# Thirteen pairs of attention score steps put side by side in TensorE's order

## The edit

In thirteen places of TensorE's list, `s`, one other piece, `s` becomes `s`, `s`, that piece. The piece is a `p` twelve times and a `g` once. No other engine's list changes. By steps (counted from 0) the pairs are, in order: 26 and 27, 35 and 36, 44 and 45 (the one with `g`), 67 and 68, 75 and 76, 77 and 78, 107 and 108, 115 and 116, 117 and 118, 127 and 128, 144 and 145, 150 and 151, 155 and 156. Pairs 44, 127 and 144 are far from the diagonal and have no bias; in pair 26 only the second step has one; in the others both do.

```diff
@@ -81,10 +81,10 @@
 ORDER = {
     "pe": (
         "iiiiiiiiiiiiiiiiiiiiivvvvqkgiiiiiiiiiiiiiiiiiiiiivvvvqkgbabaqkvvvvbaRqkvvvvbababababababababababababasCsspgssppqsspCpsspkpsspkpsspCpsspkpssp"
-        "spCpsspgsspppsspppssptspskpsspMpsspqpssppqsptspspsVpsspqpssppCsptsppsgsppsspqsspCpsspkpssptpspgssppsCpsskpsspkpsspCpspgpsspptspskpssMpsspqps"
-        "sppgpspsptspsVpsspqpsspqppssCpsstppgsspppqsspCsspkpsstppgssppsCpsskpsspkpsspCpspgpsspptspskpssMpsspqpssppgpspsptspsVpsspqpsspqppssCpsstppgsp"
-        "spcsspppssCpsscpsspstppsgpsspCsppcpsspcspsppCsspgpsspptspscpssppMspcspspgsspptspcVpccpcccctcctcmmmmmmmmmmoommoommmmmmoommoommmmmmmoommmoommm"
-        "mmoommmmmoo"),
+        "spCpsspgsspppsspppssptsspkpsspMpsspqpssppqsptssppsVpsspqpssppCsptsppssgppsspqsspCpsspkpssptpspgssppsCpsskpsspkpsspCpspgpsspptsspkpssMpsspqps"
+        "sppgpsspptsspVpsspqpsspqppssCpsstppgsspppqsspCsspkpsstppgssppsCpsskpsspkpsspCpspgpsspptsspkpssMpsspqpssppgpsspptsspVpsspqpsspqppssCpsstppgss"
+        "ppcsspppssCpsscpsspstppsgpsspCsppcpsspcsspppCsspgpsspptsspcpssppMspcssppgsspptspcVpccpcccctcctcmmmmmmmmmmoommoommmmmmoommoommmmmmmoommmoommm"
+        "mmoommmmmoo"    ),
     "act": (
         "vvkgvvkgbbkvvbklvvbbbbbbbbbbbbbeeeSgeeeeeeSkeekeeSeekeeeoooeeSgeeoooeeeeeekeeMeeeoooeeeeeeeLReoooeeeyeegeeyyeeySeeSkeeegeeeoooeeSkeekeoooeeS"
         "geeeekeeMeeeoooegeeeeeeLoooeeReeyeeygeeyySeeeeSkeegeeeoooeeSkeekeoooeeSgeeeekeeMeeeoooegeeeeeeLoooeeReeyeegeyeyeceeeySSeeceeeegoooeeeScoooee"
```

## What the kernel has to compute

```python
# x (8, 2048, 1024) f32; 4 heads, each with two score maps of head size 64, values of size 128
def reference(x, w_in, ...):
    q, k, v, g_attn, glu, g_conv, gates = jnp.split(x @ w_in[0], SPLITS, axis=-1)
    # branch A
    s_c = q_c @ k_c.T * 64 ** -0.5 + rel_bias[t5_causal_bucket(q_pos, k_pos)]   # c = 0, 1; causal
    o = (softmax(s_0) - lam * softmax(s_1)) @ v
    y_attn = (rms_norm(o) * silu(g_attn)) @ w_attn_proj
    # branch B
    a, b = jnp.split(glu, 2)
    u = layer_norm(causal_depthwise_conv(a * sigmoid(b)))                       # 31 taps
    y_conv = (silu(u) * silu(g_conv)) @ w_conv_proj + b_conv_proj
    # merge
    merged = sigmoid(gate_attn) * y_attn + sigmoid(gate_conv) * y_conv
    return layer_norm(alpha * x + merged @ w_out)
```

## The kernel as it stood

| what | value |
|---|---|
| median of 3 runs | 650.66 us (649.48 to 650.78) |
| profiled execution | 649.61 us |
| its span, slowest core | 648.1 us (cores 644.7 to 648.1 us) |
| TensorE matmuls busy | 593.0 us, 92% |
| ScalarE busy | 305.3 us, 47% |
| VectorE busy | 298.9 us, 46% |
| 200 to 350 us: TensorE / ScalarE busy | 141.77 / 118.30 us of 150 |

### Profiler output for the unedited kernel

The page is one execution under the profiler, slowest core; times in us unless marked ns, Lnnn a source line. Parts: engine busy times, 40 slices in busy tenths (PEclk is TensorE's granted clock), DMA queues, the critical chain, the costliest instruction groups (busy, mean ns, idle before and its releaser), DMA issues.

```text
span 648.1 us, 12391 instructions; the slowest of 8 cores (644.7 to 648.1 us)
## 1 busy us (share of the span) xinstructions
PE 593.0 (92%) x4223; PEld 310.2 (48%) x4282; DVE 298.9 (46%) x524; ACT 305.3 (47%) x462; POOL 214.7 (33%) x214
## 2 busy tenths in 40 slices
PE   3896999999999999899988986899999999999993
PEld 1342444454555555455544542344444444467771
DVE  1123321213666356635563676722266336634366
ACT  0221111367788778777886655322244233324442
POOL 8000000003162325222443437762222222227852
PEclk9998999999999999999999998899999999999997
DMA  8994272012301112121011434299123023112322
GB/s 110 169 154 73 62 135 36 12 51 53 77 16 40 49 37 55 43 52 43 1 40 31 73 61 97 43 165 212 36 97 131 32 66 122 74 29 82 145 90 83
DMA packets 28322, 48.27 MB, mean 74 GB/s; under 512 B 6079, under 2 KB 19812, under 8 KB 27876
## 3 DMA queue, kind: packets, MB, share of 16 engines
q0 software_dynamic: 9152, 19.93, 19.9%
q1 hardware_dynamic: 19108, 27.54, 13.8%
HBM read 50.13 MB, written 8.39 MB: 90 GB/s over the span
## 4 chain that ended last, share of the span: by engine, by line
PE 70%; DMA 8%; DVE 6%; issue 5%; POOL 4%; ACT 3%; SPq 2%; DVEq 0%; ACTq 0%; POOLq 0%
PE pd L509 43%; PE pd L673 8%; PE pd L622 8%; PE pd L564 5%; PE pd L602 5%; DMA xT<-xt 4%; DMA bcp<-b_conv_proj 2%; PE pd L592 2%; SPq L1233 1%; DMA wg<-w_gate 1%; DMA u<-upad 1%; POOL xT L1089 1%; DVE od L988 1%; ACT pT L742 1%; DVE th L825 1%
## 5 line engine op out<-in xcount | busy, mean ns | idle before, releaser
L742 ACT ACTIVATE pT<-pd 128x1024 bf16<-128x1024 f32 (+3 forms) x160 | 138.0, 901 | 37.7 <-PE pd L602 33.5
L509 PE MATMUL pd<-xT,wg 128*128 128x512 bf16 (+1 forms) x629 | 116.6, 336 | 1.5 <-DMA wg<-w_gate 0.9
L622 PE MATMUL pd<-vaug,pT 128*128 128x130 bf16 x1088 | 85.6, 221 | 2.6 <-ACT osb L751 1.7
L509 PEld LDWEIGHTS pd<-xT,wg 128*128 128x128 bf16 x640 | 62.5, 98 | 50.2 <-issue 1.4
L622 PEld LDWEIGHTS pd<-vaug,pT 128*128 128x128 bf16 x1088 | 65.2, 98 | 40.8 <-issue 31.3
L509 PE MATMUL pd<-xT,wh 128*128 128x512 bf16 x311 | 73.9, 379 | 8.3 <-DVE sga L825 3.2
L791 ACT ACTIVATE sg<-pd 128x512 f32<-128x512 f32 (+1 forms) x80 | 39.0, 508 | 87.2 <-PE pd L509 76.5
L1181 POOL TENSOR_TENSOR mergedT<-sg,sg 128x512 bf16<-128x512 f32 (+1 forms) x40 | 45.8, 1148 | 87.1 <-DVE sg L1013 87.1
L715 ACT ACTIVATE th<-pd 128x512 f32<-128x512 f32 x48 | 28.4, 599 | 75.9 <-PE pd L509 56.0
L509 PE MATMUL pd<-xT,wab 128*128 128x512 bf16 x251 | 58.1, 392 | 5.1 <-DVE vaug L891 4.7
L673 PE MATMUL pd<-wout,mergedT 128*128 128x512 bf16 x249 | 55.7, 379 | 0.5 <-POOL mergedT L1181 0.2
(11 more groups left out here) (121 smaller groups left out, 739.0 us busy)
## 6 DMA issues: line engine op xcount, KB each, us to landing
xres<-x SPq DMA_DIRECT2D x16, 512.0 KB, 3.5
y<-hres SPq DMA_DIRECT2D x14, 512.0 KB, 2.6
u<-upad SPq DMA_DIRECT2D x192, 33.8 KB, 1.9
wg<-w_gate POOLq DMA_DIRECT2D x8, 512.0 KB, 14.3
wh<-w_head POOLq DMA_DIRECT2D x3, 768.0 KB, 9.0
u<-upad SPq DMA_DIRECT2D x64, 33.7 KB, 1.9
xT<-xt POOLq DMA_DIRECT2D x8, 256.0 KB, 16.1
wab<-w_ab POOLq DMA_DIRECT2D x4, 512.0 KB, 16.7
```

What stands on the lines that cost most here:

```text
L509: ins = e.matmul(out, left(c), right(c), start=(c == 0), stop=(c == n - 1))
L622: ins = e.matmul(ps[own][:, col:col + 130], pT[i % 4][:, c, (rr - r) * 128:(rr - r + 1) * 128], vaug[:, j, h, :], start=(j == 0 and first) ...
L742: e.activation(out=pT[i % 4][:, :, 0:ncol], in_=src[:, :, 0:ncol], func=AF.Exp, scale=SCALE).then_inc(signals["exp"], 1)
```

## Forecast, written ahead of the run

The prediction took TensorE, nearly always busy from 200 to 385 us, as the limit. Waits lose 1.7 us, 0.4 us is gained, later slack absorbs some: +0.7 us, giving 651.4 us, range 649.7 to 653.0 us.

## Measured

New time over old: 1.0039, so close to no change.

The changed kernel took 653.2 us (median of 6 runs) against 650.4 us for the kernel before in the same set of runs. The ratio is 1.0039, with a 95% interval of 1.0025 to 1.0053, so it is slower by about 2.5 us (1.6 to 3.4 us).

A forecast was written before the change was run, and what follows sets the result against it.

The forecast's parts named there:

- TensorE sets the time in this stretch, so what is lost there reaches the end: From 200 to 385 us TensorE is nearly always busy with only short waits, so time saved or lost mostly reaches the end.
- slack later on: Behind the changed places, slack absorbs some of the 1.7 us lost against 0.4 us gained, leaving +0.7 us.
- Handovers (from one piece of TensorE to the next) save time: At the thirteen merges: about 0.1 us saved per far merge, 0.2 us per near one, about 2 us for thirteen.
- The second step's wait holds back the first step's scores: At 107 and 108, a 0.57 us wait for an exponential delays both steps' scores: about 0.4 us net lost, 67 the same.
- The other places, read off the exponentials of the old trace: Pairs 75 and 115 lose 0.15 us each, 77 and 117 about 0.3 each; 26, 35, 150, 155 near zero.
- Gains at places without a wait: Pair 44 gains 0.3 us; 127 and 144 gain 0.1 us, which is then swallowed.
- The two far merges in front of waits for VectorE: Pairs 127 and 144: their gain of 0.1 us is swallowed by the waits for VectorE behind them.
- The strongest case for a faster kernel: ScalarE slack on most cores keeps waits under 0.2 us, handover savings win: 649.3 us; faster by over 0.2% given 0.17.

## Looking back

### Why the prediction had the mechanism right and its size too small

The main cause of the slowdown: in a merged pair both steps' bias matmuls are issued first, the second one's wait for the exponential of two steps earlier, and TensorE takes its instructions in order, so the first step's scores are held back behind it, too. In the changed kernel these waits came to 4.0 us in 10 places, against 0.7 us in one place before, and TensorE's pieces drifted by 2.9 us. With bias and scores issued step by step and everything else as in the changed kernel, the list is back at one wait of 0.7 us, the drift was 0.5 us, and the kernel took 651.01 us instead of 653.2 us (1.0008 of the kernel before instead of 1.0039). With the exponentials ahead of the places cut to a quarter in both orders, the nine new waits were gone and the new order was 1.7 to 1.8 us ahead of the old one in the traces. A wait costs more than the idle time listed for it (that time is counted from the modelled end of the matmul ahead): in the pair at steps 107 and 108 the stretch from the first bias matmul to the projection took 2.05 us (2.27 us less the missing record) against 1.43 us with short exponentials, 0.62 us for a listed 0.47 us. Over the nine places the waits cost about 4.5 us, not 3.3 us, and the cheaper handovers there gave back 1.5 us of it. The Trainium skill ("TensorE: Matmul & The Clock Gate", part 3, "The mechanism") says that matmuls start and end in program order, and that only weight loads are pulled ahead; the trace agrees: the scores of step 107, whose banks were free, started only after a bias matmul of step 108 that had idled 0.47 us for its bank.

Point by point (a place is named by the first step of its pair):

- **TensorE sets the time in this stretch, so what is lost there reaches the end.** Right. The drift grew by 2.9 to 3.1 us on all eight cores up to 386 us, and the measured time moved by 2.5 us (1.6 to 3.4). The forecast sum, 1.7 us lost less 0.4 us gained, was cut from +1.3 to +0.7 us for slack later on. That cut was wrong: behind the changed places nothing was given back on average. Waits for VectorE farther on moved along with TensorE: the one ahead of the last transposition is 0.61 us in both traces.
- **Handovers (from one piece of TensorE to the next) save time.** Right. The traces with short exponentials give 0.15 to 0.2 us for most merges. At one place, 35, the saving is 0: the product moved behind the pair stands next to another product, and the two held TensorE for 1.12 us in a row, where they held it for 2 x 0.47 us apart. At 75 two in a row took 0.92 us, and the saving stayed. With bias and scores issued step by step the two at 35 took 0.92 us as well; what makes them take 1.12 us stays open. The prediction had said "about 2 us" for thirteen; it was 1.7 to 1.8 us.
- **The second step's wait holds back the first step's scores.** Right, and the main cause. The two places worked out from rows, 67 and 107, were forecast at 0.4 us each and lost 0.39 and 0.42 us. Some luck is in this: the exponential's end was read as half of a row of four (2.11 us after its start, where two took 1.94 us), and the 0.14 us from that end to the bias matmul were left out; the two errors nearly cancel.
- **The other places, read off the exponentials of the old trace.** This is the term that was mis-sized. Pairs 75 and 115 were put at 0.15 us each and lost 0.29; 77 and 117 at 0.3 and lost 0.47; 35, 150 and 26 at nothing and lost 0.42, 0.20 and 0.12. Together this is 1.4 us too little (2 x 0.14 + 2 x 0.17 + 0.42 + 0.20 + 0.12). At 77 and 117 part of the reason is shown: the exponentials they wait for are themselves late in the new kernel, because the pair just before had kept ScalarE idle for 0.46 us, and the old trace doesn't have that delay. With bias and scores issued step by step that gap was gone and the exponentials ended 0.35 us earlier against the pair's first bias matmul. At 35 no saving stood against the wait, which is listed with 0.28 us and cost 0.42 us. For 26 and 150 the reason was not looked into.
- **Gains at places without a wait.** The merge around a projection at 44 was put at -0.3 us and gave -0.16 us. The two far merges in front of waits for VectorE gave nothing, as forecast. With only these three and the pair at 155 merged, the kernel took 649.9 us, ratio 0.9992 (0.9983 to 1.0001).

The forecast time, 651.4 us with a range up to 653.0 us, lies 1.8 us below the measured median of 653.2 us. That is the edge of the range: the median is just outside, and 1.0039 times 650.4 us, 652.9 us, just inside. The ratio is in the class "slower by over 0.2%", which had been given 0.33, against 0.50 for "within 0.2%". Of the 2.2 us between the forecast of +0.7 and the drift of +2.9, 0.6 us is the cut for slack, and the rest is in the sizes by place, the gain at 44 with 0.14 us among them.

The strongest case for a faster kernel, that ScalarE has slack enough to keep the waits under 0.2 us, did not come about: eight of the places lost 0.2 us or more net. It describes well what happens when the exponentials are made short.

### What to carry to other kernels

Before two steps of a pipeline are put side by side on an in-order engine, compare the time at which the second one's buffer comes free with the time at which its first instruction would now be issued; what stood between them was hiding that wait. If the steps are issued in phases (all first parts, then all second parts), the wait of the last step is put on the first as well: issue step by step where a wait is likely (here 2.4 of 2.9 us came back) and in phases where it is not (a pair cost 0.96 us in phases and about 1.19 us step by step, without a wait). Don't read the second of two neighbouring changes off the old trace, since the first one moves the engine that the second waits for.

### What the runs showed of the hardware that had not been expected

The clock. At one projection near 199 us TensorE idles for VectorE, and that idle time differs between the kernels. Where it was 1.33 to 1.50 us (the kernel before, the changed one, the one with four places merged, the one with bias and scores step by step), the granted clock stayed at 1.00 on all eight cores of each, 32 cores in all. Where it was 1.58 to 1.59 us (the old order with short exponentials), the clock fell behind it on 3 of 8 cores (0, 4 and 7). Where it was 1.98 to 1.99 us (the new order with short exponentials), it fell on 6 of 8. Both rows are of the old order with short exponentials: windows of core 0, then of core 1 (stretch, length, busy of TensorE, its weight loads, VectorE, ScalarE, GpSimd, then the granted clock, the DMA share and GB/s).

```profile
200.00:203.00 3.00, 3.00 (x12) 0.71 (x11) 1.23 (x2) 0.94 (x3) 0.00 (x0) 0.56 0.05 12
200.00:203.00 3.00, 3.00 (x47) 1.70 (x40) 2.49 (x5) 2.45 (x4) 0.77 (x1) 1.00 0.04 12
```

The projection behind the wait, first core 0, then core 1, where it began at 196.31:

```profile
198.92 3.31 PE L510 MATMUL pd<-xT,wh 128*128 128x512 bf16 x8 [1.59 <-DVE sga L828]
...
196.31 1.89 PE L510 MATMUL pd<-xT,wh 128*128 128x512 bf16 x8 [1.59 <-DVE sga L828]
```

On core 0 most of the stretch ran at the lower level (1.2 GHz of 2.4), and the same 8 matmuls took 3.31 us instead of 1.89 us: 1.42 us lost. The three cores' jumps fit the kernel being 0.13% slower than the kernel before, although it does less work. That the length of the idle time decides was not tried by itself: these kernels also differ in ScalarE's work. The Trainium skill ("TensorE: Matmul & The Clock Gate", "HAM oscillation — how this bites in real kernels") says that waits between bursts of matmuls can throw the clock back to its lower level. The traces agree that it happens, with 1.42 us as the price here, but at a wait shorter than those of the page's example, and they show that the same wait of 1.59 us can leave the clock alone on another core.
